# Routed experts of at most 128 rows in split fp32r with the rows stationary

### What does this kernel compute?

```python
D_MODEL, SEQ, N_EXPERTS, TOP_K, D_FF_EXPERT = 1024, 512, 8, 2, 3584

def moe_swiglu(h, w_router, w_gate, w_up, w_down):
    logits = hf @ w_router
    top_logit, top_e = lax.top_k(logits, TOP_K)
    top_w = jax.nn.softmax(top_logit, axis=-1)
    # the rows that chose expert e, xb, go through its three matrices:
    #   (silu(xb @ w_gate[e]) * (xb @ w_up[e])) @ w_down[e]
    # and each row adds its two results, weighted with top_w

# trunk, for each layer
x = x + mix(rmsnorm(x, norm_mix[l])) @ w_out[l]
x = x + (swiglu if l % 2 == 0 else moe_swiglu)(rmsnorm(x, norm_ffn[l]))
```

### Which lines change?

An expert whose rows fit in 128 columns takes another path. Its rows (xet) are split once into a high and a low fp32r part, XS, and become the stationary operand. The weights are split tile by tile, high part by ScalarE and low part by VectorE, into buffers that were used by layer 0; the moving operand has 256 columns (128 gate and 128 up features). Three products (high by high, high by low, low by high) add up in PSUM. The gated activations are transposed on TensorE, split as well (AS), and taken as stationary operand for the down products of 512 columns, which give rows directly. Wider experts keep their fp32 products, but ScalarE and VectorE split the weights for every expert, and PE waits for the split in both paths. In both, the four gate/up tiles of a trip now come before its down products. GUR holds split gate/up tiles 1 and 2 and then the split down loads. Buffers move, the read of the next rows goes to SyncE's queue, 16 more blocks of zeros are written to DRAM in layer 0, and the convolutions of the mixer are called in another order.

```diff
+    xet = m(4096, 8, CAP)
+    actb = m(18432, 4, CAP)
+    tail = REG[:, 12288:15360]
+    xrow = tail[:, 0:2048].rearrange("p (s w) -> p s w", s=2)
+    pm = tail[:, 0:4 * CAP].rearrange("p (t w) -> p t w", t=NT)
+    sgb = tail[:, 2048:2048 + 2 * CAP].rearrange("p (s w) -> p s w", s=2)
+    logit_rows = tail[0:NE, 2560:3072]
+    yrow = m(0, 2, 1024)
+    yt = m(2048, 8, CAP)
+    gfin = MIX[:, 6:8, :].rearrange("p k w -> p (k w)")
+    turned_x = HTL[:].rearrange("p k w -> p (k w)")
+    XS = turned_x[:, 0:2048].rearrange("p (v k c) -> p v k c", v=2, k=KD)
+    AS = turned_x[:, 2048:3072].rearrange("p (v f c) -> p v f c", v=2, f=4)
+    split_d = HTH[:].rearrange("p (v k) w -> p v (k w)", v=2)
+    gu_s = [split_d, GUR[:, 0], GUR[:, 1], DR[:]]
+    d_s = [GUR[:, 0], GUR[:, 1]]
...
+                for e in range(NE + 1, TURNS + 1):
+                    sp.dma_start(moe_in[e * CAP:(e + 1) * CAP, :], a["zeros"]).then_inc(sem("slots_blank"), 16)
...
+            def expert_loads(turn, e):
+                with sp.Fori(0, GT) as i:
+                    load = turn * GT + i
+                    for j in range(1, 4):
+                        sp.wait_ge(sem("eact_ready"), load * 4 + (j + 1))
+                        sp.dma_start(gu_w[:, j, :], a["moe_gu"][e * FTE + 4 * i + j]).then_inc(gu_full[j], 16)
+                    for g in range(2):
+                        sp.wait_ge(sem("d_done"), load * 2 + (g + 1))
+                        sp.dma_start(d_w[:, g, :].rearrange("p (f w) -> p f w", f=2),
+                                     a["moe_d"][e, bass.ds(4 * i + 2 * g, 2)].rearrange("f p w -> p f w")).then_inc(d_full[g], 16)
+                    sp.wait_ge(sem("eact_ready"), load * 4 + 5)
+                    sp.dma_start(gu_w[:, 0, :], a["moe_gu"][e * FTE + 4 * i + 4]).then_inc(gu_full[0], 16)
+                sp.wait_ge(sem("x_scattered"), 16 * 2 * NT)
+                filled(sp, moe_x_use(turn, 3))
+                for s, (lo, n) in enumerate(SLOTS):
+                    sp.dma_start(xrow[0:n, s, :], moe_in[bass.ds((turn + 1) * CAP + lo, n), :]).then_inc(sem("x_row"), 16)
+            with sp.Fori(0, NE) as e:
+                expert_loads(e, e)
...
         def rows_turned(turn):
+            pe.wait_ge(sem("eact_split"), turn * (4 * GT) + 4)
             for k in range(4):
-                u = moe_x_use(turn, k)
-                bank = claim(pe, u)
+                bank = ps[k]
...
+        def wide_expert(turn, width):
             with pe.Fori(0, GT) as i:
                 load = turn * GT + i
+                for j in range(4):
+                    pe.wait_ge(sem("w_split"), nth_split(load, f"gu{j}"))
+                    pe.wait_ge(sem("eact_split"), load * 4 + (j + 1))
+                    w = gu_w[:, j, :].rearrange("p (s k c) -> p s k c", s=2, k=KD)
+                    for s in range(2):
+                        for k in range(KD):
+                            ins = mm(ps[j][:, 256 * s:256 * s + width], w[:, s, k, :], xet[:, k, 0:width],
+                                     start=(k == 0), stop=(k == KD - 1))
+                    done(ins, moe_tile_use(turn, i, j))
+                    if j:
+                        pe.wait_ge(sem("eact_ready"), load * 4 + (4 + j))
+                        pe.sem_inc(sem("eact_turned"), 1)
                 for g in range(2):
+                    pe.wait_ge(sem("w_split"), nth_split(load, f"d{g}"))
                     if g == 0:
                         pe.wait_ge(sem("y_clear"), turn * 4 + 4)
                     w = d_w[:, g, :].rearrange("p (f c) -> p f c", f=2)
                     for f in range(2):
+                        pe.wait_ge(sem("eact_ready"), load * 4 + (4 + 2 * g + f + 1))
                         for d in range(KD):
                             ins = mm(ps[4 + d // 2][:, 256 * (d % 2):256 * (d % 2) + width], w[:, f, d * P:(d + 1) * P],
                                      actb[:, 2 * g + f, 0:width], start=False, stop=True, skip_group_check=True)
                     ins.then_inc(sem("d_done"), 1)
+                    if g == 0:
+                        pe.wait_ge(sem("eact_ready"), load * 4 + 8)
+                        pe.sem_inc(sem("eact_turned"), 1)
+        def narrow_expert(turn):
+            def gate_up(load, i, j):
+                pe.wait_ge(sem("w_split"), nth_split(load, f"gu{j}"))
+                pe.wait_ge(sem("eact_split"), load * 4 + (j + 1))
+                w = gu_s[j].rearrange("p v (s k c) -> p v s k c", s=2, k=KD)
+                o = ps[j][:].rearrange("p (s c) -> p s c", s=2)[:, :, 0:P]
+                for n, (xv, wv) in enumerate(((0, 0), (0, 1), (1, 0))):
+                    if j == 0 and n != 1:
+                        pe.wait_ge(sem("x_low" if n else "x_high"), turn + 1)
+                    for k in range(KD):
+                        ins = mm(o, XS[:, xv, k, :], w[:, wv, :, k, :], start=(n == k == 0), stop=(n == 2 and k == KD - 1))
+                done(ins, moe_tile_use(turn, i, j))
+            def turn_act(load, j):
+                pe.wait_ge(sem("eact_ready"), load * 4 + (4 + j + 1))
+                nc.tensor.transpose(ps[j][:, P:2 * P], actb[:, j, 0:P], ident).then_inc(sem("eact_turned"), 1)
+            def down(load, f):
+                g = f // 2
+                if f == 0:
+                    pe.wait_ge(sem("y_clear"), turn * 4 + 4)
+                if f % 2 == 0:
+                    pe.wait_ge(sem("w_split"), nth_split(load, f"d{g}"))
+                pe.wait_ge(sem("eact_split"), load * 4 + (4 + f + 1))
+                w = d_s[g].rearrange("p v (f c) -> p v f c", f=2)
+                for av, wv in ((0, 0), (0, 1), (1, 0)):
+                    for half in range(2):
+                        ins = mm(ps[4 + half][:], AS[:, av, f, :], w[:, wv, f % 2, half * 512:(half + 1) * 512],
+                                 start=False, stop=True, skip_group_check=True)
+                if f % 2:
+                    ins.then_inc(sem("d_done"), 1)
+            with pe.Fori(0, GT) as i:
+                load = turn * GT + i
+                gate_up(load, i, 0)
+                gate_up(load, i, 1)
+                turn_act(load, 0)
+                gate_up(load, i, 2)
+                turn_act(load, 1)
+                gate_up(load, i, 3)
+                turn_act(load, 2)
+                down(load, 0)
+                down(load, 1)
+                turn_act(load, 3)
+                down(load, 2)
+                down(load, 3)
...
+        def expert(turn, width):
+            for k in range(4):
+                evacuated(pe, moe_x_free(turn, k))
+            pe.sem_inc(sem("x_scaled"), 1)
+            if width > P:
+                wide_expert(turn, width)
+                rows_turned(turn + 1)
+                results_turned(turn)
+            else:
+                narrow_expert(turn)
+                rows_turned(turn + 1)
+                pe.wait_ge(sem("d_done"), turn * (2 * GT) + (2 * GT + 2))
+                pe.sem_inc(sem("y_turned"), 4)
...
+        def weight_high(tile, dst, src, full, count):
+            act.wait_ge(full, count)
+            fn(dst[:, 0, :], src, ACT.Copy).then_inc(sem("w_high"), 1)
+        def gu_high_of(load, j):
+            weight_high(f"gu{j}", gu_s[j], gu_w[:, j, :], gu_full[j], load * 16 + (16 * gu_before[j] + 16))
+        def d_high_of(load, g):
+            act.wait_ge(sem("d_done"), load * 2 + (g + 1))
+            weight_high(f"d{g}", d_s[g], d_w[:, g, :], d_full[g], load * 16 + (16 * d_before[g] + 16))
         def rows_scaled(turn):
                     ins = fn(xet[:, 2 * k + q, 0:CAP], bank[:, 256 * q:256 * q + CAP], ACT.Identity,
                              scale=pcol(1, "g_ffn", 2 * k + q))
                 free(ins, u)
+            for k in range(4):
+                evacuated(act, moe_x_free(turn, k))
+            fn(XS[:, 0], xet[:, :, 0:P], ACT.Copy).then_inc(sem("x_high"), 1)
...
+            def silu(turn, i, j):
+                load = turn * GT + i
+                u = moe_tile_use(turn, i, j)
+                act.wait_ge(sem("eact_ready"), load * 4 + (j + 3))
+                fn(sgb[:, j % 2, 0:CAP], filled(act, u)[:, 0:CAP], ACT.Silu).then_inc(sem("esilu"), 1)
+            def act_high(load, j):
+                act.wait_ge(sem("eact_turned"), load * 4 + (j + 1))
+                fn(AS[:, 0, j, :], ps[j][:, P:2 * P], ACT.Copy).then_inc(sem("eact_high"), 1)
             with act.Fori(0, PASSES) as p:
                 with act.If(n_max > p * CAP):
                     with act.Fori(0, NE) as e:
                         turn_ = p * NE + e
                         with act.Fori(0, GT) as i:
+                            load = turn_ * GT + i
+                            act.wait_ge(sem("d_done"), load * 2 + 1)
+                            gu_high_of(load, 1)
+                            act.wait_ge(sem("d_done"), load * 2 + 2)
+                            gu_high_of(load, 2)
+                            silu(turn_, i, 0)
+                            gu_high_of(load, 3)
```

(119 more changed lines are left out.)

2 lines of the change are left out of this document (removed).

### What does the profiler show before the change?

The page is one execution under the profiler, slowest core; times in us unless marked ns, Lnnn a source line. Parts: engine busy times, 40 slices in busy tenths (PEclk is TensorE's granted clock), DMA queues, the critical chain, the costliest instruction groups (busy, mean ns, idle before and its releaser), DMA issues.

```text
span 2683.4 us, 41149 instructions
## 1 busy us (share of the span) xinstructions
PE 2477.6 (92%) x16396; PEld 2201.1 (82%) x16397; DVE 749.7 (28%) x1346; ACT 475.9 (18%) x925; POOL 237.4 (9%) x152
## 2 busy tenths in 40 slices
PE   7978988999998888987999998999999999999995
PEld 6767745888887667644999998999998999999994
DVE  2564554444442555552001000001001010100103
ACT  3332223222214322231001001001001010100101
POOL 2523100000003524101000000000000000000001
PEclk9978989999999988988999999999999999999997
DMA  4305433222203202002887775556787788888884
GB/s 171 90 27 193 151 104 121 106 100 94 78 0 126 87 16 79 32 1 111 303 296 261 266 269 178 189 190 212 289 292 258 283 290 295 292 298 294 295 296 170
DMA packets 89084, 483.08 MB, mean 180 GB/s; under 512 B 8688, under 2 KB 8832, under 8 KB 56480
## 3 DMA queue, kind: packets, MB, share of 16 engines
q1 hardware_dynamic: 82864, 459.98, 48.1%
q10 hardware_dynamic: 3840, 13.63, 1.7%
q0 software_dynamic: 2304, 8.39, 0.8%
HBM read 465.45 MB, written 37.81 MB: 188 GB/s over the span
## 4 chain that ended last, share of the span: by engine, by line
issue 55%; PE 35%; DVE 6%; DMA 2%; POOL 1%; ACT 1%; DVEq 0%; POOLq 0%; ACTq 0%
PE ps L660 7%; PE ps L662 7%; PE ps L661 7%; PE ps L1006 5%; PE ps L873 2%; PE ps L856 1%; DVE MIX L1686 1%; DMA moe_in<-M,n_int 1%; PE ps L964 1%; PE ps L646 1%; POOL M L1602 0%; DVE X L2024 0%; DVE M L1976 0%; PE ps L953 0%; POOL X L1606 0%
## 5 line engine op out<-in xcount | busy, mean ns | idle before, releaser
L1129 PE MATMUL ps<-M,REG 128*128 128x128 f32 (+3 forms) x7168 | 892.9, 286 | 28.7 <-issue 28.7
L1129 PEld LDWEIGHTS ps<-M,REG 128*128 128x128 f32 x7168 | 881.6, 193 | 30.8 <-issue 30.8
L1139 PE MATMUL ps<-M,REG 128*128 128x128 f32 (+3 forms) x3584 | 452.7, 285 | 4.0 <-DVE M L2166 4.0
L1139 PEld LDWEIGHTS ps<-M,REG 128*128 128x128 f32 x3584 | 442.2, 192 | 4.2 <-DVE M L2166 4.2
L2166 DVE TENSOR_TENSOR M<-ps,M 128x208 f32<-128x208 f32 x224 | 83.9, 375 | 1231.1 <-ACT M L1521 1230.6
L1521 ACT ACTIVATE M<-ps 128x208 f32<-128x208 f32 x224 | 76.8, 343 | 1229.3 <-PE ps L1129 1212.5
L660 PE MATMUL ps<-HTH,GUR 128*128 128x512 f32 x352 | 137.7, 391 | 4.2 <-DVE HTL L1646 4.2
L1006 PE MATMUL ps<-REG,MIX 128*128 128x512 f32 x256 | 132.6, 676 | 8.6 <-issue 8.6
L660 PE MATMUL ps<-HTH,CHR 128*128 128x512 f32 x336 | 138.3, 412 | 1.9 <-DVE HTP L1646 1.9
L661 PE MATMUL ps<-HTL,GUR 128*128 128x512 f32 x352 | 137.4, 390 | 0.0
L662 PE MATMUL ps<-HTH,GUR 128*128 128x512 f32 x352 | 137.4, 390 | 0.0
(11 more groups left out here) (306 smaller groups left out, 2373.4 us busy)
## 6 DMA issues: line engine op xcount, KB each, us to landing
REG<-in_moe_gu SPq DMA_DIRECT2D x224, 1024.0 KB, 4.8
REG<-in_moe_d SPq DMA_DIRECT2D x112, 1024.0 KB, 5.0
REG<-in_w_in SPq DMA_DIRECT2D x50, 512.0 KB, 3.9
REG<-in_ffn_gu SPq DMA_DIRECT2D x22, 1024.0 KB, 5.2
moe_out<-in_zeros SPq DMA_DIRECT2D x16, 832.0 KB, 24.2
REG<-in_ffn_d SPq DMA_DIRECT2D x11, 1024.0 KB, 5.0
REG<-in_w_out SPq DMA_DIRECT2D x4, 2048.0 KB, 10.1
moe_in<-in_zeros SPq DMA_DIRECT2D x9, 832.0 KB, 22.5
```

Source lines behind the costliest of these rows:

```text
L1129: ins = mm(bank[:, 256 * s:256 * s + width], w[:, s, k, :], xet[:, k, 0:width], start=(k == 0), stop=(k == KD - 1))
L1139: ins = mm(ps[4 + d // 2][:, 256 * (d % 2):256 * (d % 2) + width], w[:, f, d * P:(d + 1) * P], actb[:, 2 * g + f, 0:width], start=False, s ...
```

### What were the times without the change?

| | |
|---|---|
| median of 3 runs | 2686.77 us (2686.54 to 2691.38) |
| the profiled execution's own time | 2685.16 us |
| its span in the profile | 2683.4 us |
| PE busy | 2477.6 us (92%) |
| PEld busy | 2201.1 us (82%) |
| DVE busy | 749.7 us (28%) |
| ACT busy | 475.9 us (18%) |
| POOL busy | 237.4 us (9%) |
| HBM read, written | 465.45 MB, 37.81 MB |

### What happened to the run time?

New time over old: 0.952, so faster.

The changed kernel takes 2554.6 us (median of 4 runs, 2550.6 to 2568.0) against 2686.7 us before: the ratio is 0.952, with a 95% interval of 0.9485 to 0.9549, so it is 132 us faster. The profiled execution was the longest of the four (2568.0 us), so the two traces account for 117 us of span (2683.4 to 2566.1 us).

The account below looks back on a forecast made before the run. TensorE was taken to bound the narrow experts; -88 us from their trips, +20 us between experts and +3 us for zero writes and convolutions summed to -65 us, so 2622 us, range 2570 to 2690.

Parts of the forecast that it names:

- TensorE bounds the narrow experts before the change: In a narrow expert of the kernel before, TensorE was taken as the bound, busy 50.00 of 50 us.
- A 256-column fp32r product every 111 ns: Narrow gate and up products: half of 222 ns for 512 columns, 10.7 us a trip, plus 5.3 us of down products.
- 18.8 us for a trip: Narrow trip after the change, down from 21.3 us: 2.5 us saved in each of 35 trips, 88 us.
- three limits near 17 us: Narrow trip: TensorE about 16.5 us, VectorE 16.5 us, loads 17 us at least, joined by in-order hand-overs and single weight buffers.
- The mixer at 0 to 5 us slower: Extra zero writes and moved convolutions together put at 0 to 5 us, entered in the sum as +3 us.
- 20 us for the splitting between experts, 2 to 3 us for each: Between experts, splitting x and two weight tiles adds about 2 to 3 us per expert, 20 us.
- The strongest way to the other side: Narrow products wait 184 ns for weight loads: trip 23.6 us, kernel about 2790 us; slower was given 0.18.

### Why was the prediction right in direction and too small?

The main cause of the 132 us is the form of TensorE's products in the five narrow experts. Their trips (seven to an expert, each with four gate and up tiles and the down products that belong to them) fell from 21.44 to 18.04 us, 35 x 3.4 = 119 us, and with only the products of the narrow experts put back to plain fp32, all splitting kept, the trips were at 21.44 us again and the kernel took 2676.3 us, 122 us more. A second, separate cause is the order of the mixer's convolutions: alone it took 17 us off the kernel before, and putting the old order back made the changed kernel 13 to 21 us slower.

**TensorE bounds the narrow experts before the change: right.** 21.44 us of a trip were 21.44 us of PE time, and the rebuilt fp32 path gave the same number beside a busy VectorE. The trace shows why fp32r pays although it forms three products for one: the 256 columns hold gate and up together, so three fp32r products stand in place of two fp32 products. An fp32 product of 128 columns leaves two records, 111.7 ns apart, so 223 ns. The Trainium skill, "FP8 and Floating Point Precision", section "TensorE Precision Notes", says that true fp32 takes four passes through the array. The trace agrees: at a granted clock of 1.00, 223 ns at 2.4 GHz are 535 cycles, 4.2 for each of 128 columns. A tile's 16 gate and up products took 16 x 0.223 = 3.6 us; 24 fp32r products of 256 columns take 24 x 0.120 = 2.9 us.

**A 256-column fp32r product every 111 ns: nearly.** I halved the 222 ns of 512 columns. The pace is 120 ns, so the 96 products of a trip take 11.5 us, not 10.7 us; and 12 down products of 512 columns take 2.86 us, 238 ns each and not 222 ns, which makes 5.7 us and not 5.3 us. TensorE's part is 17.7 us, not 16.5 us. This term was too small by 1.2 us per trip, against the change.

**18.8 us for a trip: the step that failed.** I saw three limits near 17 us and added about 2 us for hand-overs between them. There were no such losses: TensorE works 17.7 us and waits 0.3 us in a trip of 18.04 us. That the trip came out only 0.8 us off is partly luck, since the TensorE term too small by 1.2 us stood against the 2 us for hand-overs. The next limit is well below. With one of the three products left out the trip fell to 15.77 us, and there VectorE was busy 97% of the time and the DMA share was 1.00 at 396 GB/s. I had put VectorE at 16.5 us by adding mean durations, while three trips of its work take 45.7 to 46.5 us, and the loads at 17 us by scaling 305 GB/s at a share of 0.83. Both are under 16 us. TensorE alone sets the trip. That the slack of 2.3 us (18.04 less 15.77) is why the hand-overs cost nothing is argued and not tested; but even without that slack, with the product left out, most trips took 15.77 us, 0.5 us above VectorE's busy time, and some 16.3 to 18.6 us. The 35 steady trips of 18.04 us were worth 119 us, not 88 us: 31 us of the miss.

**The mixer at 0 to 5 us slower: wrong in sign.** I read the move of the convolutions as neutral. The kernel before had TensorE waiting 16.9 us in each layer for VectorE to finish the decay product of the gated linear attention, which stood behind three convolutions; with all convolutions moved behind it the wait is 6.6 us. The order alone made the kernel before 17.0 us faster. Putting the old order back took the changed kernel to 2575.2 us, 20.6 us above its median of four runs and 12.6 us above a single run on the same chip. That is 16 to 24 us of the miss. The wait of 16.9 us stood in the old trace's list of waits, but ahead of 1250 us, and the prediction rests on the waits from 1250 us on.

**20 us for the splitting between experts, 2 to 3 us for each: the sum about right, its parts not.** In the profiled execution the first trips of the narrow experts take 19.5, 20.6, 24.3, 25.0 and 24.7 us where steady ones take 18.04 us. Against steady trips that is 24 us, where the kernel before lost 8 us, so 16 us; a second profile gives 15 us. The passages themselves are 5.8 us longer in the first profile and 1.8 us shorter in the second, so that the whole is 13 to 21 us. But the last three experts, all narrow, lost 6 to 7 us each in their first trips, where the kernel before lost 0.1 us, and the first expert's first trip lost 6.4 us less than before (1.5 us above a steady trip, against 7.9 us). That these offset each other to a sum near 20 us is luck. The passage from one narrow expert to the next, from the changed kernel's timeline:

```profile
2256.84 1.06 ACT L1607 ACTIVATE HTL<-M 128x1024 fp32r<-128x1024 f32 x1
2257.80 2.03 ACT L1657 ACTIVATE M<-ps 128x512 f32<-128x512 f32 x4
...
2257.94 3.14 PE L1187 MATMUL ps<-HTH,HTL 128*128 128x256 f32 x24 [2.79 <-ACT HTL L1607]
...
2261.69 3.71 ACT L1586 ACTIVATE GUR<-REG 128x2048 fp32r<-128x2048 f32 x2 [1.87 <-issue]
2263.63 4.50 DVE L2166 TENSOR_TENSOR GUR<-REG,GUR 128x2048 fp32r<-128x2048 f32 x2 [2.27 <-ACT GUR L1586]
...
2266.05 4.81 PE L1187 MATMUL ps<-GUR,HTL 128*128 128x256 f32 x24 [4.97 <-DVE GUR L2166]
```

ScalarE scales and splits the new rows, copies out the old results, and only then makes the high parts of tiles 1 and 2, so PE stands 4.97 us before tile 1; the tile after the wait takes 4.65 us and not 2.9 us, and the granted clock of the stretch from 2258 to 2283 us is 0.86. The wide experts hid their splitting, as said: 23.52, 32.48 and 22.24 us for a steady trip before and after.

**The strongest way to the other side**, that each fp32r product would wait 184 ns for its weight load: it didn't happen. I had divided the busy time of the load records by their number. Those 184 ns are the length of a record, and records overlap: the fp32 loads of the kernel before have a mean of 193 ns and come every 111.7 ns.

```profile
L1129 PEld LDWEIGHTS ps<-M,REG 128*128 128x128 f32 x7168 | 881.6, 193 | 30.8 <-issue 30.8
```

A floor is there, but lower. With the operands exchanged, so that 48 products of 128 columns replaced 24 of 256, they came every 113 ns, and the trip took 27.9 us, more than plain fp32's 21.44 us. So the rows as stationary operand are what made fp32r pay.

The Trainium skill, "TensorE: Matmul & The Clock Gate", section "LDWEIGHTS (loading the stationary operand)", gives the time of a load in ns as its columns divided by 1.2, so by estimate 107 ns for 128 columns. The trace comes near that at full clock, with 113 ns for a load and its product; at a granted clock of 0.52 it doesn't, since the same products took 10.30 us / 48 = 215 ns.

The two profiled executions add up: 119 us from the steady trips, 2 us more from the last trips (17.7 us for 21.6 us) and 21 us ahead of the experts, less 16 us in the narrow experts' first trips, 6 us in the passages, 2 us in the wide experts and 2 us at the end, make 117 us (before rounding). The medians differ by 132 us, since the profiled execution of the change was 13 us above its median. In a second profile, at 2562.6 us, the steady trips were the same 18.03 to 18.08 us and the passages between experts 7.7 us shorter, most of it in one wait of PE behind the widest expert, 4.5 us for 10.5 us. So part of the 13 us is likely scatter of the passages; no execution at the median was profiled, and the rest stays open.

### What carries over to other kernels?

When the weights have to change for every product and few rows move, exchange the operands so that many columns pass over each load; three fp32r products of 256 columns (360 ns here) then beat the two fp32 products of 128 whose work they do (447 ns), where three would not beat one. When several engines come close to one time per trip, don't add an allowance for hand-overs without a row that shows one: take for each engine the time in which it is busy, overlaps counted once, and not the sum of mean durations. Here TensorE was 2 us above the rest and set the trip alone. And look through the old trace's waits in every stretch that a diff touches, also where it seems only to move calls.

### What did the runs show of the hardware?

- Fp32r products with a weight load each came every 113 ns with 128 columns, 120 ns with 256 and 222 to 238 ns with 512 at full clock: halving 256 columns saved 7 ns.
- After 10.35 us without work the tile products of 128 columns took 10.3 us at a granted clock of 0.52 and 5.4 us at 1.00, so that floor follows the clock. They ran back to back for 41 us at the lower of the two levels, and the granted clock rose only while the 512-column products behind them ran (4.17 us for the first 12, 2.98 us for the next); the first trips of the other four narrow experts show the same.
- The loads reached 396 GB/s at a DMA share of 1.00; shares of 0.83 and 0.94 gave 305 and 350 GB/s, so scaling by the share came out 6 to 8% too low.
